# Where the output weights are loaded: inside attention's page rings or at the start of the projection

**Profiler page.** How to read it: one execution, slowest core, us unless ns; L and a number is a source line. 1 busy time by engine, 2 the same in 40 slices (tenths; PEclk the granted TensorE clock), 3 DMA queues, 4 the chain that set the end, 5 groups by cost and what they waited for, 6 DMA issues and landing times. The chain is left out here.

```text
span 3162.5 us, 53918 instructions
## 1 busy us (share of the span) xinstructions
PE 2831.5 (90%) x17499; PEld 1452.7 (46%) x17499; DVE 1257.6 (40%) x2627; ACT 920.0 (29%) x2039; POOL 443.8 (14%) x780
## 2 busy tenths in 40 slices
PE   4999999996999999999987999269999999999930
PEld 1444444444676767666663554233333333333310
DVE  2333333334777777777763555600000000000028
ACT  1222222223666666666640111001111111111114
POOL 0000000001333333332320100000000000000024
PEclk7999999997999999999998999579999999999975
DMA  8322311105998998898856552079998667556659
GB/s 280 110 92 98 105 42 40 42 35 182 335 339 315 333 315 295 314 326 295 309 199 194 187 173 97 9 292 314 330 343 290 224 231 263 193 195 219 222 187 336
DMA packets 278950, 687.84 MB, mean 218 GB/s; under 512 B 29150, under 2 KB 30558, under 8 KB 278614
## 3 DMA queue, kind: packets, MB, share of 16 engines
q1 hardware_dynamic: 208558, 455.20, 42.4%
q0 software_dynamic: 64656, 219.07, 19.1%
q10 hardware_dynamic: 5528, 11.02, 1.0%
HBM read 604.28 MB, written 80.90 MB: 217 GB/s over the span
## 5 line engine op out<-in xcount | busy, mean ns | idle before, releaser
L472 PE MATMUL z<-w_in_sb,hT 128*128 128x512 f32 (+1 forms) x1360 | 600.3, 595 | 0.6 <-ACT hT L519 0.6
L472 PEld LDWEIGHTS z<-w_in_sb,hT 128*128 128x128 f32 (+1 forms) x1360 | 248.8, 187 | 303.6 <-issue 303.5
L1065 POOL DMA_DIRECT2D v_ring<-cache_v x512 | 278.0, 543 | 629.3 <-PE ps_o L1175 530.1
L2139 PE MATMUL e_gu<-wg,xT 128*64 128x512 f32 x1312 | 295.4, 603 | 15.5 <-DMA wg<-w_exp_gate 15.4
L2167 PE MATMUL e_y<-wd,ehT 128*64 128x512 f32 x1312 | 293.8, 601 | 16.5 <-DMA wd<-w_exp_down 16.5
L2139 PE MATMUL e_gu<-wu,xT 128*64 128x512 f32 x1312 | 288.7, 592 | 6.2 <-DMA wu<-w_exp_up 6.2
L1145 PE MATMUL ps_turned<-ident,k_ring 128*128 128x128 f32 x2048 | 280.8, 279 | 1.4 <-DMA k_ring<-cache_k 1.3
L1145 PEld LDWEIGHTS ps_turned<-ident,k_ring 128*128 128x128 f32 x2048 | 227.7, 142 | 99.7 <-issue 93.6
L1250 ACT ACTIVATE kTs<-ps_turned 128x512 f32<-128x512 f32 x384 | 222.2, 597 | 131.6 <-PE ps_turned L1145 129.7
L2210 DVE TENSOR_TENSOR hh<-e_gu,sg 128x512 f32<-128x512 f32 x41 | 28.4, 692 | 579.0 <-PE e_gu L2139 579.0
L1278 ACT ACTIVATE p_probs<-p_scores,neg_chunk_max 128x512 f32<-128x512 f32 (+3 forms) x320 | 196.5, 624 | 35.1 <-DVE neg_chunk_max L1405 34.0
(11 more groups left out here) (330 smaller groups left out, 3201.0 us busy)
## 6 DMA issues: line engine op xcount, KB each, us to landing
v_ring<-cache_v POOLq DMA_DIRECT2D x512, 256.0 KB, 5.2
k_ring<-cache_k SPq DMA_DIRECT2D x512, 256.0 KB, 5.2
wg<-w_exp_gate SPq DMA_DIRECT2D x33, 2048.0 KB, 9.7
wu<-w_exp_up SPq DMA_DIRECT2D x33, 2048.0 KB, 11.6
wd<-w_exp_down SPq DMA_DIRECT2D x33, 2048.0 KB, 9.6
scratch_y<-y SPq DMA_DIRECT2D x41, 512.0 KB, 9.3
V<-w_ada SPq DMA_DIRECT2D x10, 2048.0 KB, 8.0
w_in_sb<-w_in SPq DMA_DIRECT2D x5, 2048.0 KB, 18.1
```

What stands on the lines that cost most here:

```text
L472: last = pe.matmul(z[0:R, c, :], hT[:, k, 0:R], w[:, k, c * 512:(c + 1) * 512], start=(k == 0), stop=(k == KD - 1))
L1065: eng.dma_start(ring[:, u, j, :], cache[0, ds(page, 1)].rearrange(layout)).then_inc(arrived[u], 16)
L2139: last = pe.matmul(ps_gu[rows, n, :], xT[:, k, rows], w[:, s, k, :], start=(k == 0), stop=(k == KD - 1), skip_group_check=True)
```

**Old kernel.**

| what | value |
|---|---|
| time, median of 3 | 3163.67 us (3161.27 to 3165.42) |
| time of the profiled execution | 3164.04 us, span in the trace 3162.5 us |
| mean granted TensorE clock | 0.943 |
| TensorE busy | 2831.5 us (90% of the span) |
| last attention copy (`o_new`) starts, takes | 1662.80 us, 0.68 us |
| first DMA issue of the projection | 1665.11 us |
| TensorE clock, 1640-1650, 1650-1655, 1655-1660, 1660-1665 us | 1.00, 0.52, 0.80, 1.00 |
| TensorE clock, 1670-1680, 1680-1690, 1690-1700, 1700-1720 us | 0.50, 0.96, 0.73, 0.88 |
| DMA GB/s, 1665-1670, 1670-1675, 1675-1680, 1680-1690, 1690-1700 us | 175, 400, 362, 205, 210 |
| TensorE busy, 1850-1960 us | all of it, clock 1.00 |

**Task.**

```python
def decoder_layer(x, c, pos, chunk_len, attend, lam, lam_init, p):
    ...
    o_a = diff_head_out(attend(q, k, v, lam), p['g_attn'], lam_init)   # RMSNorm per head * g_attn * (1 - lam_init)
    o_b, v_rows = chunk_spatial_gate(u, gv, p['g_v'], p['g_mlp'], p['w_s'], p['b_s'], chunk_len)
    mix = jnp.concatenate([o_a, o_b], axis=-1) @ p['w_out']            # (rows, 1024) @ (1024, 1024)
    x = x + mod[2][:, None, :] * mix
    h2 = modulate(x, p['g_norm2'], mod[3], mod[4])
    ff = hier_moe(h2, ...)
    ...
```

**Change tried.** The two rings become one buffer `rings`, allocated outside attention, and `w_out` is a view of its first 8192 columns: half 0 lies in slots 0 and 1 of the key ring, half 1 in slot 2 of the key ring and slot 0 of the value ring. Its two loads are issued at the end of attention, each once the last reader of its slots is done. `pick` goes to slot 2 of the value ring, and is issued ahead of the last store of `o`; `swap` has a buffer of its own and is loaded at the start of attention. The projection no longer loads `w_out`, and multiplies `g_attn` by `1 - LAM_INIT` within the first `norm_o`, ahead of its last multiplication, where this was done before all of it. The projection's other buffers are now allocated above attention's outer ones.

```diff
+        rings = mem["rings"]
+        k_ring = rings[:, 0:K_RING * PS * QKW].rearrange("p (u j n) -> p u j n", u=K_RING, j=PS)
+        v_ring = rings[:, K_RING * PS * QKW:].rearrange("p (u j n) -> p u j n", u=V_RING, j=PS)
+        w_out = mem["w_out"]
...
-        pick = k_ring[:, 0].rearrange("p j n -> p (j n)").rearrange("p (b h s) -> p b h s", b=DB, h=H)
-        swap = k_ring[:, 1, 0, 0:P]
+        pick = v_ring[:, 2].rearrange("p j n -> p (j n)").rearrange("p (b h s) -> p b h s", b=DB, h=H)
+        swap = sb("c_swap_sb", [P, P])
...
+                sp.dma_start(swap[:], io["c_swap"]).then_inc(pick_in, 16)      # at the start of attention
                 sp.wait_ge(table_in, 16)
...
-                    elif what == "store_o":
+                    elif what == "store_o" and where[0] < NT - 1:
                         store_o(*where)
+
+                def load_w_out(half):
+                    sp.dma_start(w_out[:, half], io["w_out"][0].rearrange("(k p) n -> p k n", p=P)[:, :, half * 512:(half + 1) * 512])\
+                        .then_inc(mem["w_out_loaded"][half], 16)
+                sp.wait_ge(pv_done, ALL - 2)
+                sp.dma_start(pick, io["c_pick"]).then_inc(pick_in, 16)
                 wait_turned(sp, "turn_k", ALL - 1, H - 1)
-                sp.dma_start(pick, io["c_pick"]).then_inc(pick_in, 16)
-                sp.dma_start(swap, io["c_swap"]).then_inc(pick_in, 16)
+                load_w_out(0)
+                store_o(NT - 1)
+                sp.wait_ge(pv_done, ALL - 1)
+                load_w_out(1)
...
-                for half in range(2):                                          # projection, SyncE
-                    cols = slice(half * 512, (half + 1) * 512)
-                    sp.dma_start(w_out[:, :, cols], io["w_out"][0].rearrange("(k p) n -> p k n", p=P)[:, :, cols])\
-                        .then_inc(w_out_in[half], 16)
...
+                    if k == 0:                                                 # projection, in norm_o
+                        dve.wait_ge(gains_in, 16)
+                        chain.link(v.tensor_scalar(g_attn[:], g_attn[:], 1.0 - LAM_INIT, None, ALU.mult))
                     v.tensor_tensor(oa[0:R, u, :], osq[0:R, :], g_attn[0:R, :], ALU.mult).then_inc(oa_ready, 1)
...
-                dve.wait_ge(gains_in, 16)
-                chain.link(v.tensor_scalar(g_attn[:], g_attn[:], 1.0 - LAM_INIT, None, ALU.mult))
                 norm_o(0)
...
+            mem["rings"] = sb("rings", [P, (K_RING + V_RING) * PS * QKW], ctx=attn)
+            mem["w_out"] = mem["rings"][:, 0:KD * D].rearrange("p (a k n) -> p a k n", a=2, k=KD)
             attention(nc, io, dram, mem)
```

More of the change, by code:

```diff
@@ L918, in attention @@
         table = sb("pages", [1, DB * NPG], I32)
-        k_ring = sb("k_ring", [P, K_RING, PS, QKW])
-        v_ring = sb("v_ring", [P, V_RING, PS, AW])
+        rings = mem["rings"]
+        k_ring = rings[:, 0:K_RING * PS * QKW].rearrange("p (u j n) -> p u j n", u=K_RING, j=PS)
+        v_ring = rings[:, K_RING * PS * QKW:].rearrange("p (u j n) -> p u j n", u=V_RING, j=PS)
+        w_out = mem["w_out"]
         kTs = sb("kTs", [P, 2, H, W])
@@ L959, in attention @@
         pT_new = spare[0:ST, 2048:2048 + DB * P].rearrange("p (b t) -> p b t", b=DB)
-        pick = k_ring[:, 0].rearrange("p j n -> p (j n)").rearrange("p (b h s) -> p b h s", b=DB, h=H)
-        swap = k_ring[:, 1, 0, 0:P]
+        assert (ALL - 3) % V_RING == 2 and (ALL - 2) % V_RING == 0 and QKW == AW
+        pick = v_ring[:, 2].rearrange("p j n -> p (j n)").rearrange("p (b h s) -> p b h s", b=DB, h=H)
+        swap = sb("c_swap_sb", [P, P])
         ps_r = ctx.enter_context(nc.psum_tensor("ps_turned", [P, BANKS, W], F32))
@@ L1230, in _ @@
                 pe.wait_ge(o_kept, PAIRS)
-                pe.matmul(ps_o[:, 0:2 * DB], swap, both[:].rearrange("p a b -> p (a b)"), start=True, stop=True).then_inc(swapped, 1)
+                pe.matmul(ps_o[:, 0:2 * DB], swap[:], both[:].rearrange("p a b -> p (a b)"), start=True, stop=True).then_inc(swapped, 1)
                 pe.wait_ge(scaled, 1)
@@ L1485, in project @@
         ident, eps = mem["ident"], mem["eps"]
-        w_out = sb("w_out_sb", [P, KD, D])
+        w_out, w_out_in = mem["w_out"], mem["w_out_loaded"]
         w_r = sb("w_router", [P, KD, NR])
@@ L1513, in project @@
         mods_in = sem("p_mods_in")
-        w_out_in = [sem("w_out_in0"), sem("w_out_in1")]
         router_in = sem("router_in")
@@ L1619, in mix @@
                         lhs = oaT[:, u, kk, 0:R] if kk < H else (obT[:, u] if k else mem["obT_new"])[:, kk - H, 0:R]
-                        last = pe.matmul(ps_w[0:R, u, half, :], lhs, w_out[:, kk, half * 512:(half + 1) * 512],
+                        last = pe.matmul(ps_w[0:R, u, half, :], lhs, w_out[:, half, kk, :],
                                          start=(kk == 0), stop=(kk == KD - 1))
@@ L2478, in program @@
             "w_in_loaded": [ctx.enter_context(nc.semaphore(f"w_in_loaded{c}")) for c in range(INW // 512)],
+            "w_out_loaded": [ctx.enter_context(nc.semaphore(f"w_out_loaded{a}")) for a in range(2)],
             "used_semaphores": [],
@@ L2503, in program @@
                 front(nc, io, out, dram, mem)
+            mem["rings"] = sb("rings", [P, (K_RING + V_RING) * PS * QKW], ctx=attn)
+            mem["w_out"] = mem["rings"][:, 0:KD * D].rearrange("p (a k n) -> p a k n", a=2, k=KD)
             attention(nc, io, dram, mem)
-        nc.clear_and_free_semaphores(mem["used_semaphores"])
-        nc.all_engine_barrier()
-        project(nc, io, dram, mem)
+            nc.clear_and_free_semaphores(mem["used_semaphores"])
+            nc.all_engine_barrier()
+            project(nc, io, dram, mem)
         routed = {
```

**Outcome.** Run time went down by 0.62%.

The changed kernel takes 3143.28 us (median of 4 runs, 3141.01 to 3144.91), the kernel before 3163.08 us beside it: a ratio of 0.9938, 95% interval 0.9923 to 0.9953, which is 19.8 us less, by the interval 15 to 24. In a second set of runs it was 3142.01 against 3160.25 us, ratio 0.9945 (0.9931 to 0.9958), 18.2 us less.

A forecast was written before the change was run, and what follows sets the result against it. TensorE was taken as bound by waits, above all for transfers, between attention and the projection's second tile. Terms -2.7, -2.6, -1.0, -6.0 and -2.5 sum to -14.8 us, less 0.8 kept back: -14, so 3149.7 us, range 3145 to 3155.

The forecast's parts named there:

- The second tile's idle time: Projection's second tile: without w_out's 4.2 MB, o_in lands 9 to 15 us sooner; most of TensorE's 6.00 us idle goes, -6.0.
- The next eight matmuls at the high clock: Behind the second tile's idle time: the clock stays up, eight matmuls take 3.6 us instead of 6.13, -2.5.
- The norm under the wait for g_attn: Projection's first tile: the norm's last multiplication directly follows the scaling of g_attn, at about 1669.9 instead of 1672.55, -2.6 us.
- The wait for w_out: Projection's first tile: the wait for w_out, still 1.0 us after the copy ending at 1674.40, goes, -1.0.
- The wait for swap: Attention's end: ScalarE's last copy, not swap's load, releases the row statistics exchange, -3.2 us; taken as -2.7 for DMA sharing.
- 0.8 us kept back: Reserve for the extra load at the start of attention and its like: the sum of -14.8 us becomes -14.
- The rival that the prediction named: Attention's end: w_out and pick delay the last value pages by 10 us; only 3.6 us gained, ending at 3170 us.
- the router's small rows: Projection's start, within the rival: o_in is late for these rows and not for w_out; only the first tile's 3.6 us gained.

**Why the prediction was right in its mechanism and too small.**

The prediction was 3149.7 us, 14 less than before, within 3145 to 3155; 3143.28 was measured. Its argument was that waits for transfers bound TensorE between the end of attention and the projection's second tile, that the change takes them away, and that what they give up stays given up. That was right. The main cause of the gain is that the 4.2 MB of `w_out` no longer travel in the projection's first 30 us. With these loads alone put back, the stretch from attention's last copy of `o_steps` to the second tile's second group of matmuls took 58.7 us; it took 42.7 and 44.0 in two traces of the changed kernel and 59.2 before, and the kernel was 13.6 us slower than with the change. Between the second tile's second group and the last tile's first residual operation, TensorE's busy part, all eight traces took 263.6 to 263.7 us, so nothing was given back there.

Step by step, the predicted gain against the traces of before and after:

- *The second tile's idle time, -6.0 us, as o_in lands 9 to 15 us sooner.* `o_in`, the second tile's input, was ready 14.4 us sooner after the projection's first issue, and the idle time of 6.0 us went. Of the 14.4 us, 5.5 are its earlier issue (10.3 us after the first issue before, 4.8 after) and 8.9 its shorter way from issue to use (19.2 and 10.3 us).
- *The next eight matmuls at the high clock, -2.5.* Measured -2.4. The four transposes ahead of them took 0.66 us and not 1.11, which made 0.5 more; the prediction left them out.
- *The norm under the wait for g_attn, -2.6.* The norm's last multiplication followed the scaling of `g_attn` by 0.5 us in both traces of the change and by 3.1 before: -2.7. From the first issue it is -3.1 in the first trace, since `g_attn` was there 0.4 us sooner after its issue, and -2.7 in the second. The prediction added this to the gain from `w_out` as if either stood by itself. It doesn't: on the kernel before, the new order alone gave nothing (ratio 0.9994, 0.9984 to 1.0004), for the first tile's multiplication with `w_out`, the first mix, waited for `w_out` until 10.4 us after the first issue all the same.
- *The wait for w_out, -1.0.* Measured -0.9.
- *The wait for swap, -3.2, of which 0.5 was taken off for contention.* Measured -3.1. `pick` and `w_out` kept the DMA engines at 403 GB/s from 1640 to 1645 us, and the exchange still followed ScalarE's copy at once. With `pick` and `swap` loaded late again in the changed kernel it followed 3.4 us later.
- *0.8 us kept back for an extra load at attention's start and the like.* Nothing answered to it.
- *Not in the prediction.* The picking matmuls behind the exchange took 0.75 us longer than before in the first trace of the change and 1.5 in the second. The first mix's first eight matmuls, in part at the low clock, took 1.1 and 0.8 us less than the 6.36 before. That these 1.1 us belong to the change isn't shown: the eight took 5.0 to 6.4 us in eight traces and didn't follow the wait ahead of them (6.36 behind 1.4 us before, 5.43 behind 3.5 us with the loads of `w_out` put back, 5.04 behind 14.3 us with these loads behind the second tile's input).

So the mechanism held, and the step that failed is the size of the sum, in two places. Within the stretch it was -14.0 predicted, -16.5 measured (-15.2 by the second trace): 1.3 us were taken off for contention and the like, which cost nothing, and the second tile's transposes were left out; the rest is the first mix, which was shorter, the picking matmuls, which were longer, and in the first trace `g_attn`, 0.4 us sooner. And all code outside the stretch was put at nothing, with a range that made no room for it: between the medians' 19.8 and 18.2 us and the stretch, some 3 us are left in both comparisons.

Where those 3 us come from stays open in part. Traces of kernels that have the changed attention, or most of it, start the last copy of `o_steps` anywhere from 1642.1 to 1646.2 us (five traces); those with the old code at 1645.5, 1646.3 and 1646.6. The means differ by 2.2 us, 0.8 of them ahead of attention in unchanged code. Attention itself, from its first copy into `q_all` to the last copy of `o_steps`, took 903.32 to 905.65 us in the five and 905.85 to 906.17 in the three: no overlap, and means 1.4 us apart. So the changed attention is probably a little faster. A part is TensorE's wait for the first key page (0.8 to 1.3 us in the three; 1.0, 0.6 and three times none in the five); why it is shorter, and where the rest comes from, no run shows. From the last tile's first residual operation to the end it is 1187.9 to 1192.5 us in the five traces with the changed projection or most of it, and 1190.2 to 1193.0 in the three others; that overlaps, and is variation as far as is known. The intervals of the two comparisons, 15 to 24 and 13 to 22 us, hold 16 us as well.

The rival that the prediction named, the last value pages held up by `w_out` and `pick`, didn't come about: the matmuls on the last two steps' pages took 1.98 us with the change and 1.96 before. Nor were the router's small rows what kept `o_in` late: they are issued in the changed kernel too, and it was there after 15.1 us.

**What to carry to other kernels.**

At a stage's start, add up the bytes that must land before the first work of the second tile; if that sum sets the pace, as here, moving a transfer within the queue may only move the wait (with the two loads of `w_out` behind the second tile's input the kernel took 3164.76 us, against 3161.95 before), and it pays to issue it in the stage before, into buffers whose last reader is done. Waits that stand one behind another don't add up: take the last one away first, or the gain of the others vanishes in it. When an idle time of TensorE goes, price the low clock of everything right behind it: here the transposes, 0.5 us, and the next eight matmuls, 2.4. And before a difference of one or two us outside the changed code is put down to anything, take the same stretch from several traces.

**What the runs showed of the hardware.**

- The 64 picking matmuls, the same instructions on the same shapes, took 8.54 to 10.14 us in eight traces. Around them the granted clock was 0.52, 0.80 and 1.00 before (5 us each from 1650 on) and 0.63, 0.68 and 1.00 after (from 1645 on). Their length didn't follow the idle time ahead: with the wait for `swap` in place they took 8.54, 8.62, 8.70 and 10.11 us, without it 8.87, 9.29, 10.08 and 10.14. The Trainium skill, "TensorE: Matmul & The Clock Gate", section "What's actually happening", says that how many matmuls run at the low clock varies between runs of one kernel; the two traces of the changed kernel agree, with 9.29 and 10.08 us. All three traces of the old attention have 8.5 to 8.7 us, though, and all five of the changed one, where `pick` lies in another slot, 8.9 to 10.1; whether that is more than chance, no run shows.
- Issues on SyncE took longer with the loads of `w_out` just ahead: in the trace before, the issue of `x_sample` right behind them took 5.30 us and that of the router's second weights 11.08, in the trace after 0.87 and 6.05; with the loads put back into the changed kernel they took 5.41 and 11.22. So `o_in` was issued 10.3 us after the projection's first issue before, and 4.8 after.

```profile
1666.60 5.30 SPq L1559 DMA_DIRECT2D x_res<-x_sample  x1
...
1675.44 0.43 SPq L1552 DMA_DIRECT2D o_in<-scratch_o  x1
...
1681.65 11.08 SPq L1575 DMA_DIRECT2D w_router<-w_router_e  x1
```

```profile
1660.87 0.87 SPq L1570 DMA_DIRECT2D x_res<-x_sample  x1
...
1665.27 0.43 SPq L1563 DMA_DIRECT2D o_in<-scratch_o  x1
...
1668.12 6.05 SPq L1582 DMA_DIRECT2D w_router<-w_router_e  x1
```

- Issued ahead of `w_out`, `o_in` was there 10.6 us after its issue; behind it, 19.2. The Trainium skill, "DMA: Bandwidth & Descriptors", section "Queues, rings and completion order", says that each DMA engine takes the descriptors of a queue in the order of its ring; these two times agree.
